# One mixer, two 512-token tiles: taking the first half of a hybrid backbone tile by tile

## The chip, the cores and the metric

The kernel runs on all eight cores of one Trainium2 chip. The batch is split over the cores: each core computes 4 prompt sequences of 256 tokens and 1 sample sequence of 1024 tokens with all weights, and the cores do not talk to each other. The metric is the device time of the slowest core in microseconds (us); lower is better. Matmul operands are bf16 and accumulation is f32. The weights lie in memory as f32 and are turned into bf16 by the DMA that loads them.

## The reference

Two layers with a hidden width of 1024. Each has a mixer and then a SwiGLU feed-forward network (FFN) of width 2816; both are fed by an RMSNorm whose scale and shift come from a small matmul of a condition vector (adaLN), and both end in a gated residual. Layer 0's mixer is a recurrent one, layer 1's is a token-mixing MLP that the change does not touch.

```
mod  = silu(cond) @ mod_w + mod_b        # 6 vectors: shift, scale, gate for mixer and for FFN
h    = rmsnorm(x) * g * (1 + mod[1]) + mod[0]
xx, y = split(h @ w_in);  y = gelu(y);  xx = conv4(xx) + b       # width 1024 each
r  = sigmoid(xx @ ga_w[z] + ga_b[z]);  i = sigmoid(xx @ gx_w[z] + gx_b[z])   # z = forward, backward
a  = exp(-8 r softplus(-lam));  bx = sqrt(1 - a^2) * (i * xx)
s_t = a_t s_{t-1} + bx_t                 # scan over tokens, forward and backward
x += mod[2] * (((s_fwd + s_bwd) * y) @ w_out)
h  = rmsnorm(x) * g' * (1 + mod[4]) + mod[3]
x += mod[5] * ((silu(h @ w_gate) * (h @ w_up)) @ w_down)
```

The prompt's scans start at zero for each sequence of 256 tokens, and their last states are an output. The sample's scans start from given states and run over all 1024 tokens.

## The kernel before

A core's 2048 tokens are four tiles of 512: tiles 0 and 1 are the prompt (the first half), tiles 2 and 3 the sample (the second half). `x_fm` holds the residual stream with features on the partitions (8 blocks of 128 features by 2048 tokens, f32), `h` the normed input in bf16, `MS` the mixer's gated output of a half, and `FS` the FFN's inner activations of a half, for a group of at most 8 blocks of 128 of the 22. So the FFN of a half goes in three groups (`FGROUPS`): gate and up matmuls of the group into `FS`, then the down matmuls, added to `x_fm` on VectorE (DVE) by `resid`. All weights pass through rings of buffers in SBUF: `ringF` (4 slots of 512 KB) and `ringM` (3 slots of 256 KB).

The order of the work is not written by hand. Each call records a task with its engine, its dependencies (through the `Res` of each buffer), a duration and a priority (`P.prio`, lower goes first). `schedule` (line 180) lays all tasks out in time with these durations, a table switch of `SWP`, and `DMA_RATE` for the transfers. What comes out is a fixed order of instructions for each engine, and at run time each engine goes through its list in order, waiting on semaphores. The DMAs of weights are issued by GpSimd (POOL) in such a list too, those of `x_fm` and the outputs by SyncE (SP).

The start: `load_x(0)` and 8 pieces of the condition matmul's weights (`mod_piece(0, 0, kc)`, 1 MB each in memory, 512 KB in SBUF), which give shift and scale of layer 0's first norm; then `load_x(1)`, which waits for `P.lastmm`, and the norms of tiles 0 and 1. `norm_stats` squares a tile on ScalarE (ACT), sums with 8 matmuls against ones, and takes Ln and Exp on ACT; `norm_apply` does 8 pairs of a DVE and an ACT instruction.

The recurrent mixer `lru(0, ...)` (line 588) loops over 8 blocks `c` of 128 features. For each block it loads the two blocks of `w_in` and the gate weights, makes 4 diagonal matrices `dcv` for the convolution on DVE, and does both tiles' `wy` matmuls with a gelu into `MS` first; then, for tile 0 and then tile 1, 8 `wx` matmuls, 4 for the convolution and 4 for the gates, 4 tanh, 2 exp, 2 squares and 2 square roots on ACT, and the products, scans and sums on DVE. One block of one tile needs a set of buffers (`LSet`); there are three, the third one in `FS`. Exp, gelu and sqrt need different tables of ACT, and tanh goes with exp or with gelu (`SETS`).

After the 8 blocks `out_proj_tl` (128 matmuls for the two tiles) and the FFN norms of tiles 0 and 1 follow. Then `ffn(0, 0)` is the work of low priority on the tensor engine (PE), while the second half's mixer `lru(1, ...)`, which takes both tiles at once in 1024 wide instructions with one set of buffers, goes beside it with a higher priority. Tiles 2 and 3 were loaded and normed during the first half's mixer (`load_x(tt, extra=A["_hold"])`, after its fourth block). Layer 0 ends with `ffn(0, 1)`, and then comes layer 1.

## Time and profile before

| | |
|---|---|
| time, median of 3 runs | 1594.59 us (1594.46 to 1595.69) |
| time of the profiled execution | 1595.31 us |
| its span, slowest core (core 5) | 1593.7 us |
| spans of the eight cores | 1586.6 to 1593.7 us |
| PE busy | 1423.1 us (89%) |
| DVE busy | 892.3 us (56%) |
| ACT busy | 631.3 us (40%) |
| POOL busy | 189.4 us (12%) |
| granted TensorE clock, mean of core 5 | 0.950 |

The span goes from the first to the last instruction of a core, and the profiled execution's own time has 1.6 us more. A busy share is an average over stages that differ, so the table alone does not say what bounds any one of them.

### The profile page before, as it was taken

How to read it: one execution, taken by the hardware profiler on the slowest of the kernel's cores; microseconds unless marked ns; L12 is line 12 of the kernel's file. 1: busy time of each engine (PE TensorE's matmuls, PEld its weight loads, DVE VectorE, ACT ScalarE, POOL GpSimd, SP SyncE). 2: the span in 40 equal slices, each digit the busy share in tenths (PEclk: the TensorE clock that was granted, in tenths of full speed). 3: DMA queues.
4: the chain of work that ended last, by engine and by line, in shares of the span. 5: the costliest groups of instructions: out<-in, count | busy, mean ns of one | idle time of the engine just before them, and what ended most of it. 6: DMA issues, size and time to landing. Idle time of an engine off the chain costs nothing.

```text
span 1593.7 us, 19372 instructions; the slowest of 8 cores (1586.6 to 1593.7 us)
## 1 busy us (share of the span) xinstructions
PE 1423.1 (89%) x6592; PEld 623.9 (39%) x6592; DVE 892.3 (56%) x1323; ACT 631.3 (40%) x870; POOL 189.4 (12%) x345
## 2 busy tenths in 40 slices
PE   1376837699999999999999999999999999999996
PEld 0022313243444344444444444444444444444442
DVE  0249766557778665554773364617756445544445
ACT  2479983755575615352103121641124014101013
POOL 3012131011101011001111110011100000000000
PEclk9578967799999999999999999999999999999998
DMA  9976510355743474454363683543333445744433
GB/s 177 191 115 105 119 33 14 57 89 94 119 67 61 69 120 69 71 86 74 67 107 65 114 139 57 83 60 53 54 47 66 81 72 98 160 80 71 77 60 123
DMA packets 49906, 138.00 MB, mean 87 GB/s; under 512 B 5010, under 2 KB 7186, under 8 KB 49812
## 3 DMA queue, kind: packets, MB, share of 16 engines
q0 software_dynamic: 41008, 119.82, 46.6%
q1 hardware_dynamic: 8804, 16.96, 3.4%
q8 instruction: 55, 0.90, 0.2%
q14 instruction: 39, 0.32, 0.1%
HBM read 248.14 MB, written 8.42 MB: 161 GB/s over the span
## 4 chain that ended last, share of the span: by engine, by line
PE 78%; ACT 6%; issue 5%; DMA 5%; DVE 4%; DVEq 0%; ACTq 0%; SPq 0%; POOLq 0%
PE pb L107 78%; DMA x_fm<-xin 3%; ACT reg L102 2%; DMA ringF<-modw 2%; ACT L102 2%; ACT h L102 1%; DVE x_fm L109 1%; DVE reg L113 1%; DVE reg L112 1%; DVE reg L111 1%; DMA ringF<-ffn_d 1%; DMA ringF<-ffn_u 0%; DVE MS L109 0%; ACT MS L102 0%; ACT FS L102 0%
## 5 line engine op out<-in xcount | busy, mean ns | idle before, releaser
L107 PE MATMUL pb<-h,ringF 128*128 128x512 bf16 x2816 | 629.7, 382 | 16.0 <-ACT rstd L102 8.7
L107 PEld LDWEIGHTS pb<-h,ringF 128*128 128x128 bf16 x2816 | 273.0, 98 | 351.6 <-issue 34.0
L107 PE MATMUL pb<-FS,ringF 128*128 128x512 bf16 x1408 | 315.1, 381 | 5.1 <-DVE FS L112 3.0
L109 DVE SCALAR_TENSOR_TENSOR x_fm<-pb,modT,x_fm 128x512 f32<-128x512 f32 x256 | 191.4, 750 | 186.0 <-PE pb L107 185.6
L102 ACT ACTIVATE tff<-pb 128x512 f32<-128x512 f32 x176 | 105.0, 597 | 438.2 <-PE pb L107 437.8
L109 DVE SCALAR_TENSOR_TENSOR tff<-tff,pb 128x512 f32<-128x512 f32 x176 | 120.7, 686 | 193.9 <-ACT tff L102 193.9
L107 PEld LDWEIGHTS pb<-FS,ringF 128*128 128x128 bf16 x1408 | 136.5, 98 | 172.4 <-issue 13.6
L107 PE MATMUL pb<-h,ringM 128*128 128x512 bf16 x656 | 155.4, 391 | 13.7 <-ACT h L102 9.4
L112 DVE TENSOR_TENSOR FS<-tff,pb 128x512 bf16<-128x512 f32 x176 | 120.7, 686 | 76.1 <-PE pb L107 74.2
L102 ACT ACTIVATE h<-x_fm 128x1024 bf16<-128x1024 f32 x80 | 83.2, 1054 | 199.0 <-DVE x_fm L109 197.6
L102 ACT ACT_TABLE_LOAD x74 | 94.9, 1283 | 56.8 <-PE pb L107 33.8
L109 DVE SCALAR_TENSOR_TENSOR tmpn<-x_fm,amod,rstd 128x512 f32<-128x512 f32 x128 | 91.7, 748 | 32.6 <-ACT rstd L102 20.0
L102 ACT ACTIVATE h<-tmpn,modT 128x512 bf16<-128x512 f32 x128 | 87.3, 715 | 53.5 <-DVE tmpn L109 53.4
L107 PEld LDWEIGHTS pb<-h,ringM 128*128 128x128 bf16 x656 | 64.6, 100 | 95.4 <-issue 23.9
L107 PE MATMUL pb<-reg 128*128 128x512 bf16 (+1 forms) x344 | 70.4, 332 | 28.3 <-ACT FS L102 15.9
L102 ACT ACTIVATE reg<-pb,dcol 128x512 f32<-128x512 f32 x108 | 67.5, 689 | 53.4 <-PE pb L107 53.1
L107 PE MATMUL pb<-MS,ringM 128*128 128x512 bf16 x384 | 84.8, 379 | 0.0
L107 PE MATMUL pb<-h,onesB 128*128 128x512 bf16 x160 | 43.5, 427 | 44.4 <-DVE dcol L111 30.3
L112 DVE TENSOR_TENSOR reg<-reg 128x1024 f32<-128x1024 f32 (+1 forms) x73 | 70.1, 977 | 8.9 <-ACT reg L102 8.6
L106 POOL DMA_DIRECT2D ringF<-ffn_g x44 | 23.4, 532 | 340.2 <-PE pb L107 334.7
L107 PE MATMUL pb<-reg,h 128*128 128x512 bf16 x256 | 60.5, 379 | 0.0
L102 ACT ACTIVATE reg<-reg 128x512 f32<-128x512 f32 (+1 forms) x76 | 58.5, 807 | 0.2
(97 smaller groups left out, 926.9 us busy)
## 6 DMA issues: line engine op xcount, KB each, us to landing
ringF<-modw POOLq DMA_DIRECT2D x44, 512.0 KB, 7.7
...
x_fm<-xin SPq DMA_DIRECT2D x4, 2048.0 KB, 22.5
...
```

The lines of the kernel that those rows point to most:

```text
L102: "activation": lambda e, a, k: e.activation(*a, **k),
L106: "dma_start": lambda e, a, k: e.dma_start(*a, **k),
L107: "matmul": lambda e, a, k: e.matmul(*a, **k),
L109: "scalar_tensor_tensor": lambda e, a, k: e.scalar_tensor_tensor(*a, **k),
L111: "tensor_scalar": lambda e, a, k: e.tensor_scalar(*a, **k),
L112: "tensor_tensor": lambda e, a, k: e.tensor_tensor(*a, **k),
L113: "tensor_tensor_scan": lambda e, a, k: e.tensor_tensor_scan(*a, **k),
```

## The change

The first half's mixer is done for tile 0 alone, then for tile 1. Tile 0's `out_proj`, its FFN norm and the first FFN group (8 of 22 blocks, tile 0 only) are recorded ahead of tile 1's mixer, at their own priorities (`ep` for the group's DVE and ACT work); the first group is done for tile 1 alone after that (`segs`). So that both passes find their weights, the `w_in` blocks for `wx`, the gate weights and half of the blocks for `wy` are kept in the part of `x_fm` that belongs to tiles 2 and 3 (`wsrc_a`, `keep`); the other `wy` blocks are loaded twice. Tiles 2 and 3 are therefore loaded only after the last reader of the kept weights (`kw`). The first FFN group's weights are loaded twice as well, once for each tile.

Tile 0's mixer takes its blocks in pairs: on ACT all tanh of a pair come before its exps, all squares before its square roots, and the gelus of the next pair after them. It has four sets of buffers, one of them in the `h` of tiles 2 and 3 and one in `FS`; tile 1's mixer uses three and is not paired. `dcv` is made once for each block and tile. `norm_first` multiplies tile 0 by its reciprocal norm before the condition matmul is done, and applies scale and shift afterwards, 6 blocks on DVE and 2 on ACT. The small table load `pcol` has its own resource (`PC`) and no longer waits for the memsets. `load_x(1)` waits for a piece of the second group of condition weights, and these pieces use 3 slots. Some of the planner's durations are changed too.

```diff
-SWP = 12.0
+SWP = 8.0
 TABLE_US = 1.28
-DMA_RATE = 250e3
...
-        return self._add(eng, [fn], rd, wr, extra, 0.9 if eng == "pool" else 0.1, prio, None, nbytes, dsem)
+    def split(self, fns, rds, rd, wr, prio=None):
+        for i, f in enumerate(fns):
+            self._add("pe", [f], list(rd) + [rds[i]], wr if i == 0 or i == len(fns) - 1 else [], (), 0.216, prio)
+
+    def dma(self, eng, dsem, fn, rd=(), wr=(), extra=(), nbytes=0, prio=None, slack=0.0):
...
+                pick.finish = max(pipe, clock[e]) + 1.5 + pick.slack
             else:
...
+    ringH = Ring(P, ringF.slots[0:3])
+    ringT = Ring(P, [("rt%d" % i, tff[:, i, :].bitcast(BF16), TFF[i]) for i in (1, 2, 3)] + ringM.slots)
     rot = {"n": 0, "t": 0, "s": 0}
...
-    P.dma("sp", "setup", lambda e: e.dma_start(out=pcol[:], in_=A["d_ptab"]), wr=[CONST], nbytes=139264)
+    PC = Res()
+    P.dma("sp", "setup", lambda e: e.dma_start(out=pcol[:], in_=A["d_ptab"]), wr=[PC], nbytes=139264)
...
+        wv, wres = ring.load(desc, 1 << 20, prio=prio, slack=4.0 if l == 0 and G > 0 else 0.0)
...
-        if kc == 5:
+        if l == 0 and G == 1 and kc == 0:
             P.lastmm = P.tasks[-1]
...
+    xh = FS[:].rearrange("p a b -> p (a b)").bitcast(F32).rearrange("p (k n) -> p k n", n=TT)
+
+    def norm_first(tt):
+        g, u = tt // 2, tt % 2
+        for kc in range(KC):
+            P.op("dve", lambda e: e.tensor_tensor(out=xh[:, kc, :], in0=x_fm[:, kc, tsl(tt)], in1=rstd[:, u, :], op=ALU.mult),
+                 rd=[XR[(kc, tt)], RSTD[u]], wr=[XH[kc]], dur=0.69)
+        for kc in range(KC):
+            if kc % 3 == 2:
+                P.op("act", lambda e: e.activation(out=h[:, kc, tsl(tt)], in_=xh[:, kc, :], func=AF.Identity,
+                                                   bias=modT[:, 0, kc, g:g + 1], scale=amod[:, 0, 0, kc, g:g + 1]),
+                     rd=[XH[kc], MODR[0][0]], wr=[HR[(kc, tt)]], dur=0.8)
+            else:
+                P.op("dve", lambda e: e.tensor_scalar(out=h[:, kc, tsl(tt)], in0=xh[:, kc, :], scalar1=amod[:, 0, 0, kc, g:g + 1],
+                                                      scalar2=modT[:, 0, kc, g:g + 1], op0=ALU.mult, op1=ALU.add),
+                     rd=[XH[kc], MODR[0][0]], wr=[HR[(kc, tt)]], dur=0.45)
...
 
-    def out_proj(l, key, hf, gb):
...
+            wv, wres = w128(key, m * 128, ring)
+            for tt in tts:
                 b = gb()
...
-                        rd=[wres] + [MSR[(kc, tl)] for kc in range(KC)], wr=[BANK[b]])
...
         mods = list(mods)
-        first = [True]
...
-                    for tl, tt in enumerate(tts):
+                    for tl in tls:
+                        tt = 2 * hf + tl
...
-                             rd=[BANK[bs[0]]], wr=[TFF[ti]], dur=0.6, prio=1, func="tanh")
...
+    FSF = FS[:].rearrange("p a b -> p (a b)").bitcast(F32)
+
+    def half(i):
+        sl = slice(i * TT, (i + 1) * TT)
+        return LSet(xr[:, i * 518:(i + 1) * 518], xcb[:, sl], [t[:, sl] for t in T1 + T2 + T3] + [xc[:, sl]])
+
+    SETA = [(half(0), [LR[0]]), (half(1), [LR[1]]),
+            (LSet(A["xr2"][:], h[:, 7, HT:HT + TT], [h[:, k, HT:2 * HT].bitcast(F32) for k in range(7)]), [LR[2]]),
+            (LSet(FSF[:, 3584:3843].bitcast(BF16), h[:, 7, HT + TT:2 * HT], [FSF[:, k * TT:(k + 1) * TT] for k in range(7)]), [LR[3]])]
+    SETB = [(LSet(xr, xcb, T1 + T2 + T3 + [xc]), [LR[0], LR[1]])]
...
+
+    def keep(name, key, c0, dst, res):
+        P.dma("pool", name, lambda e: e.dma_start(out=dst, in_=A[key][c0]), wr=[res], nbytes=1 << 19)
+        return dst.rearrange("p (kc n) -> p kc n", n=128), res
+
+    def wsrc_a(c):
+        if c not in kept:
+            r = list(keep("kx%d" % c, "d_lru_w_in", c, x_fm[:, c, 2 * TT:3 * TT].bitcast(BF16), KX[c]))
+            gwv = gw_load(c, x_fm[:, c // 2, 3 * TT:4 * TT].bitcast(BF16)[:, c % 2 * 512:(c % 2 + 1) * 512], "kg%d" % c, KG[c])
+            r += list(keep("ky%d" % c, "d_lru_w_in", 8 + c, x_fm[:, 4 + c, 3 * TT:4 * TT].bitcast(BF16), KY[c])) if c < 4 else [None, None]
+            kept[c] = r + [gwv, KG[c]]
+        r = list(kept[c])
+        if c >= 4:
+            r[2:4] = w128("d_lru_w_in", 1024 + c * 128, ringM)
+        return r
+
+    def lru(tts, sets, gbf, gbg, gby, wsrc, npair, hold_ms=(), hold_set=None, first=False):
+        seqd = len(tts) == 1
...
+        last_sqrt = []
+        for c0 in range(0, KC, npair):
+            st = []
+            tanhs, sqs, sqrts = [], [], []
+            for c in range(c0, c0 + npair):
...
+                wx, wxres, wy, wyres, gwv, gwres = wsrc(c)
+                for kk in range(4):
+                    P.op("dve", lambda e: e.tensor_scalar(out=dcv[:, u, kk, :], in0=identF[:], scalar1=col(R_CONVW(kk, c)),
+                                                          scalar2=None, op0=ALU.mult), rd=[CONST], wr=[DCV[u]], dur=0.21)
+                xs3 = S.xr.rearrange("p (s w) -> p s w", w=259) if seqd else None
+                for i, tt in enumerate(tts):
...
-                    P.group([(lambda e, kc=kc: e.matmul(banks[b], lhsT=wx[:, kc, :], rhs=h[:, kc, tsl(2 * hf + tl)], start=(kc == 0),
-                                                        stop=(kc == KC - 1))) for kc in range(KC)],
-                            rd=[wxres] + [HR[(kc, 2 * hf + tl)] for kc in range(KC)], wr=[BANK[b]])
...
+                    fns = [(lambda e, kc=kc: e.matmul(banks[b], lhsT=wx[:, kc, :], rhs=h[:, kc, tsl(tt)], start=(kc == 0),
+                                                      stop=(kc == KC - 1))) for kc in range(KC)]
+                    if first and c == 0:
+                        P.split(fns, [HR[(kc, tt)] for kc in range(KC)], [wxres], [BANK[b]])
+                    else:
+                        P.group(fns, rd=[wxres] + [HR[(kc, tt)] for kc in range(KC)], wr=[BANK[b]])
...
+                for i, tt in enumerate(tts):
+                    b = gby()
+                    P.group([(lambda e, kc=kc: e.matmul(banks[b], lhsT=wy[:, kc, :], rhs=h[:, kc, tsl(tt)],
+                                                        start=(kc == 0), stop=(kc == KC - 1))) for kc in range(KC)],
+                            rd=[wyres] + [HR[(kc, tt)] for kc in range(KC)], wr=[BANK[b]])
+                    P.op("act", lambda e: e.activation(out=MS[:, c, tsl(tt % 2)], in_=banks[b], func=AF.Gelu_apprx_tanh),
+                         rd=[BANK[b]], wr=[MSR[(c, tt % 2)]], extra=list(hold_ms) + last_sqrt, dur=0.6, func="gelu")
...
+                            tanhs.append(P.op("act", lambda e: e.activation(out=dst[:, isl], in_=banks[b], func=AF.Tanh,
+                                                                            bias=dcol[:, bc + z * 8 + c:bc + z * 8 + c + 1], scale=0.5),
+                                              rd=[BANK[b], CONST], wr=[dstR[i]], func="tanh"))
+            for (c, S, rxc, r1, r2, r3) in st:
+                for z in range(2):
                     nsp = dcol[:, NSP4 + z * 8 + c:NSP4 + z * 8 + c + 1]
                     P.op("act", lambda e: e.activation(out=S.T1[z], in_=S.T1[z], func=AF.Exp, bias=nsp, scale=nsp),
...
+                         rd=[CONST], wr=r1[z], extra=tanhs if npair > 1 else (), dur=0.39 + 0.43 * w, func="exp")
+                    sqs.append(P.op("act", lambda e: e.activation(out=S.T2[z], in_=S.T1[z], func=AF.Square), rd=r1[z], wr=r2[z],
...
-                    P.op("act", lambda e: e.activation(out=S.T2[z], in_=S.T2[z], func=AF.Sqrt, bias=1.0, scale=-1.0),
-                         wr=r2[z], dur=0.15 + 0.45 * w, func="sqrt")
+                    sqrts.append(P.op("act", lambda e: e.activation(out=S.T2[z], in_=S.T2[z], func=AF.Sqrt, bias=1.0, scale=-1.0),
+                                      wr=r2[z], extra=sqs if npair > 1 else (), dur=0.18 + 0.44 * w, func="sqrt"))
...
+            last_sqrt = sqrts if npair > 1 else []
...
-    load_x(1, extra=[P.lastmm])
-    norm_stats(1, B0)
-    for tt in (0, 1):
-        norm_apply(0, 0, tt)
+    norm_first(0)
     P.prio = 1
-    hold_ms.extend(snapshot([sl[2] for sl in ringG.slots[4:]]))
-    lru(0, Banks([2, 3]), Banks([1, 4, 5, 6]), Banks([0]), ringP)
-    hold_ms.clear()
-    fsA = snapshot(LR[2].all())
+    P.op("pool", lambda e: e.memset(SETA[3][0].xr, 0.0), wr=[LR[3].xr], extra=snapshot(XH), dur=0.5)
+    lru((0,), SETA, Banks([2, 3]), Banks([1, 4, 5, 6]), Banks([0]), wsrc_a, 2, hold_ms=snapshot([sl[2] for sl in ringG.slots[4:]]),
+        hold_set=(3, snapshot(XH)), first=True)
     for G in (1, 2):
         for kc in range(KC):
-            mod_piece(0, G, kc, prio=2)
-    out_proj_tl(0, "d_lru_w_out", 0, BM)
-    for tt in (0, 1):
-        norm_tile(0, 1, tt, BM)
-    P.prio = 2
-    BX = Banks([0, 1, 2])
+            mod_piece(0, G, kc, prio=2, ring=ringH)
+    load_x(1, extra=[P.lastmm])
+    norm_tile(0, 0, 1, BM)
+    P.prio = 0.5
+    out_proj(0, "d_lru_w_out", (0,), BF, ringT)
+    norm_tile(0, 1, 0, BF)
+    P.prio = 1
+    ffn(0, 0, extra=snapshot(LR[3].all()), segs=((0, (0,)),), ep=1.5)
+    lru((1,), SETA[0:3], BM, BM, BM, wsrc_a, 1)
+    A["_st"] = P.dma("sp", "stout", lambda e: e.dma_start(out=A["d_stout"], in_=stfm[:].rearrange("p c s z -> p (c s z)")),
+                     rd=[STR], nbytes=32768)
+    P.prio = 0.5
+    out_proj(0, "d_lru_w_out", (1,), BF, ringM)
+    norm_tile(0, 1, 1, BF)
+    P.prio = 1
+    kw = snapshot(KX + KG + KY)
     for tt in (2, 3):
-        load_x(tt, extra=A["_hold"])
+        load_x(tt, extra=kw)
+    hB = snapshot(LR[2].all() + LR[3].all())
     for tt in (2, 3):
-        norm_tile(0, 0, tt, BX)
-    P.prio = 1
-    lru(1, BM, BM, BM, ringM)
-    out_proj(0, "d_lru_w_out", 1, BM)
+        norm_tile(0, 0, tt, BM, extra=hB)
+    lru((2, 3), SETB, BM, BM, BM, wsrc_b, 1)
+    out_proj(0, "d_lru_w_out", (2, 3), BM, ringM)
     for tt in (2, 3):
         norm_tile(0, 1, tt, BM)
     cm_setup(BM)
-    ffn(0, 0, extra=fsA, mods=[(1, 0, kc) for kc in range(KC)])
+    ffn(0, 0, segs=((0, (1,)), (1, (0, 1)), (2, (0, 1))), mods=[(1, 0, kc) for kc in range(KC)])
     ffn(0, 1, mods=[(1, G, kc) for G in (1, 2) for kc in range(KC)])
```

## Rows read from the trace of the kernel before

**Rows 1.** The cores: span, mean granted clock.

```profile
core 5: 1593.7 us, clock 0.950
```

**Rows 2.** The page's busy times and its 40 slices of 39.8 us.

```profile
PE 1423.1 (89%) x6592; PEld 623.9 (39%) x6592; DVE 892.3 (56%) x1323; ACT 631.3 (40%) x870; POOL 189.4 (12%) x345
...
PE   1376837699999999999999999999999999999996
...
PEclk9578967799999999999999999999999999999998
```

**Rows 3.** Windows, core 5: stretch, length, each engine's busy us, clock, DMA.

```profile
0.00:48.00 48.00, 6.12 (x45) 2.33 (x46) 9.27 (x24) 14.12 (x20) 13.46 (x34) 0.92 0.98 185
48.00:95.00 47.00, 19.89 (x68) 5.34 (x68) 12.20 (x19) 24.32 (x31) 4.22 (x8) 0.50 0.94 161
95.00:254.00 159.00, 101.60 (x413) 39.08 (x414) 122.81 (x234) 136.63 (x198) 42.54 (x60) 0.79 0.47 83
254.00:304.00 50.00, 37.58 (x157) 15.55 (x156) 26.30 (x38) 24.07 (x31) 3.12 (x7) 0.84 0.35 54
304.00:676.00 372.00, 357.74 (x1653) 159.11 (x1654) 251.82 (x322) 199.36 (x256) 40.52 (x77) 0.98 0.50 81
676.00:1594.00 918.00, 900.19 (x4260) 402.51 (x4258) 469.86 (x689) 232.81 (x336) 85.59 (x160) 0.99 0.47 82
```

**Rows 4.** Timeline of PE, the start: start, us, instruction, idle before, releaser.

```profile
37.17 0.40 PE L107 MATMUL pb<-MS,condT 128*32 128x512 bf16 x4 [1.77 <-DMA MS<-modw]
...
47.96 3.57 PE L107 MATMUL pb<-h,ringM 128*128 128x512 bf16 x8 [8.81 <-ACT h L102]
...
95.57 3.25 PE L107 MATMUL pb<-h,ringM 128*128 128x512 bf16 x8 [0.57 <-ACT h L102]
```

**Rows 5.** Waits of PE from 40 to 254 us: total, times, longest.

```profile
PE pb L107 <- ACT MS L102: 25.5, 5, 11.9
...
PE pb L107 <- ACT FS L102: 15.9, 2, 14.6
```

**Rows 6.** Timeline of PE around the first half's output projection.

```profile
253.70 30.28 PE L107 MATMUL pb<-MS,ringF 128*128 128x512 bf16 x128 [10.15 <-DVE reg L108]
...
297.50 3.57 PE L107 MATMUL pb<-h,ringF 128*128 128x512 bf16 x8 [8.65 <-ACT rstd L102]
303.98 11.74 PE L107 MATMUL pb<-h,ringF 128*128 128x512 bf16 x40 [2.92 <-DVE tff L109]
...
320.12 3.62 PE L107 MATMUL pb<-h,ringM 128*128 128x512 bf16 x16
```

**Rows 7.** Windows: the first half's mixer and the norm of tile 0.

```profile
40.00:254.00 214.00, 121.52 (x481) 44.49 (x482) 140.86 (x263) 166.50 (x236) 46.76 (x68) 0.72 0.59 106
```

**Rows 8.** Groups by shape from 40 to 254 us: busy, mean ns, idle before.

```profile
L102 ACT ACT_TABLE_LOAD x30 | 38.5, 1283 | 13.5 <-PE pb L107 12.9
...
L102 ACT ACTIVATE h<-x_fm 128x1024 bf16<-128x1024 f32 x12 | 11.7, 1042 | 1.3 <-DMA x_fm<-xin 1.3
L102 ACT ACTIVATE h<-tmpn,modT 128x512 bf16<-128x512 f32 x16 | 10.8, 716 | 6.9 <-DVE tmpn L109 6.9
...
L111 DVE TENSOR_SCALAR reg<-identF,pcol 128x128 bf16<-128x128 f32 x32 | 9.0, 282 | 1.1
```

**Rows 9.** The page's groups: residual adds and the FFN's last product.

```profile
L109 DVE SCALAR_TENSOR_TENSOR x_fm<-pb,modT,x_fm 128x512 f32<-128x512 f32 x256 | 191.4, 750 | 186.0 <-PE pb L107 185.6
...
L112 DVE TENSOR_TENSOR FS<-tff,pb 128x512 bf16<-128x512 f32 x176 | 120.7, 686 | 76.1 <-PE pb L107 74.2
```

**Rows 10.** DMA from 40 to 80 us: packets, MB, share of 16 engines.

```profile
q0 software_dynamic: 1950, 5.54, 86.1%
```

**Rows 11.** The page's DMA issues: KB each, us to landing.

```profile
x_fm<-xin SPq DMA_DIRECT2D x4, 2048.0 KB, 22.5
```

**Rows 12.** Timeline of PE: second half's output projection, end of the first FFN.

```profile
570.15 10.52 PE L107 MATMUL pb<-MS,ringM 128*128 128x512 bf16 x48
...
653.77 21.36 PE L107 MATMUL pb<-FS,ringF 128*128 128x512 bf16 x96
```

194 lines of the change are left out of this document (74 added, 120 removed).

## The prediction

> **What bounds the kernel now.** I read four views: the page's slices, windows by stage, PE's waits in the weak stage, and PE's timeline at the stage's ends. The cores lie close together, so one die does not set the end [rows 1]. PE is busy in 9 tenths or more of nearly every slice from the ninth on, and the holes are in the first eight [rows 2]. The windows say it in us. From 676 us on, PE issues 4260 matmuls in 918 us, 0.2155 us each; that is its pace, and I use it as the price of a matmul. From 304 to 676 us the 1653 matmuls would need 356 of 372 us. Before 304 us there are some 680 matmuls, not half of what that time could take [rows 3]. So some 150 us are lost ahead of 304 us, and hardly any behind. A change of order can win only there.
>
> Three losses make it up. (1) Tile 0 is normed and the first `wy` group runs at 47.96 us, but block 0 then wants tile 1, whose `wy` starts at 95.57 us, after a late load and its norm [rows 4]. In these 47 us PE has 19.9 us of work, DVE 12.2 and ACT 24.3, at a clock of 0.50 [rows 3]: the lower level, 1.2 GHz. (2) From 95 to 254 us ACT is busy 136.6 us (86%) and DVE 122.8 us (77%), PE 101.6 us [rows 3]. PE waits for gelus and for the gates' tanh [rows 5], so this stage is bound by ACT and DVE together. (3) The output projection runs alone from 253.70 to 283.98 us, the FFN's first matmul comes at 297.50 us and its flow at 303.98 us [rows 6].
>
> **The change part by part.** The plan is to find when tile 1's mixer ends, and to add the rest of the kernel.
>
> *Start.* The early norm takes scale and shift off the path: the last condition matmul is at 37.17 us and stays there (it waits for its DMA [rows 4]), and `h` could be ready some 5 us before 47.96. But `out_proj`'s first three blocks have priority 0.5 and free slots, so they go into POOL's list ahead of the first `w_in` block. A cast load moves 5.54 MB in 86.1% of 40 us [rows 10], or 161 bytes per ns: 1.6 us for each 256 KB block, 4.9 us for three. I take 46 us for the start (43 to 50). `pcol` ahead of x on SP brings the sum of squares forward, but not the condition weights: nothing.
>
> *DVE.* In 40 to 254 us it works 140.9 us [rows 7], and some 5 us of the last scans follow. To do before tile 1's mixer ends: 32 more `dcv` at 0.282, 9.0 us [rows 8]; tile 0's 8 residual adds at 0.750, 6.0; its FFN norm, 8 at about the same 0.75, 6.0; the FFN group, 16 products at 0.686 and 8 residual adds, 17.0 [rows 9]. The early norm saves about 3. Sum 181 us.
>
> *ACT.* 166.5 us [rows 7], less 8 squares of tiles 2 and 3 that now come later (8.3), plus tile 0's FFN norm (4 at 1.042, 8 at 0.716, Ln, Exp and two table loads at 1.283: 13.8) and 8 tanh at about 0.6 (4.8): 177 us. The table loads were 30, about 6 of them for norms [rows 8], so 1.5 for a block and tile; a pair needs 3 loads for two, again 1.5. I count pairing as nothing on tile 0, and take nothing for tile 1 either, up to 12 loads (15 us) more.
>
> The row has 1.283 us for a table load, and all 13.5 us of idle time before them is waiting, 12.9 of it for PE [rows 8]. The Trainium skill, "ScalarE: Activation LUTs", section "What ACT_TABLE_LOAD costs", adds a drain of about 1.38 us to each switch, 2.66 us in all. By it 12 loads more would be 32 us in place of 15; the trace does not show the drain, and nothing here uses it.
>
> *Mixer's end.* At the old shares of 95 to 254 us, ACT's 177 us take 206 us (at 86%) and DVE's 181 us take 236 us (at 77%). DVE had no need to be denser then; with up to four sets and tile 0's work beside tile 1's it has more to choose from. I take 85%, 214 us, so 260 us. Bounds: 93% on both, 242 us; the old 77% of DVE, 282 us.
>
> *After it.* 64 matmuls of `out_proj` take half of the old 30.28, 15.1 us; from there to the first FFN matmul 13.5 us, as before (283.98 to 297.50) [rows 6]. FFN of tile 1 starts at 260 + 15.1 + 13.5 = 288.6 us. In the old kernel 1593.7 - 304.0 = 1289.7 us followed, plus 8 matmuls that had run (1.7 us) [rows 6]. Less tile 0's first group: 8 x 2 x 8 = 128 matmuls and 64 of the down projection, 192 x 0.2155 = 41.4 us, now hidden beside tile 1's mixer, where PE has 24 matmuls (5.2 us) per 11 us or so of DVE. Plus 16 sums of squares of tiles 2 and 3 that move behind (3.4 us).
>
> *DMA.* A 512 KB piece is 3.26 us at 161 bytes per ns [rows 10]. The first group for one tile needs 12 of them, 39 us, for 41 us of PE: just enough. Tile 1's pass also carries all 8 condition pieces of layer 1: 20 pieces, 65 us, for 44 us of PE. Second-half mixer work fills most of the gap once it has begun; four slots are filled ahead. I take 7 us lost (0 to 21).
>
> 161 bytes per ns written are 322 read, as the source is f32 [rows 10]. The Trainium skill, "DMA: Bandwidth & Descriptors", section "Bandwidth", gives a core about 358 GB/s when its neighbour streams too; by that 20 pieces would take 59 us, and the loss would be 1 us in place of 7.
>
> *Second-half mixer.* It used to start at 320.12 us [rows 6] and reach `out_proj` at 570.15 [rows 12], 250 us, with one set of buffers. Its x is now requested after the last kept weights are read, about 10 us before 260, and takes 22.5 us [rows 11]: 273 us, then two norms of about 13.5 us of ACT each, so 300 us. It then reaches `out_proj` at 550, and with 28 us of matmuls and 16 us of norm is done at 594. `ffn(0, 0)`, the work that covers it, ended at 653.77 + 21.36 = 675.1 us [rows 12]; it now ends at 288.6 + (675.1 - 304.0) - 41.4 + 3.4 + 7 = 629 us. So 35 us of cover are left, and a delay up to that costs nothing. Beyond it each us of delay is one at the end.
>
> Sum: 288.6 + 1289.7 + 1.7 - 41.4 + 3.4 + 7 = 1549.0 us of span. The profiled execution had 1.6 us beside its span and was 0.7 us over the median: 1550 us.
>
> **The rivals.** *The stage is dense.* ACT and DVE both at 93%, no DMA loss: 18 + 7 us less, 1525 us. For it: two tiles' chains and more sets. Against: both engines at 93% need a perfect order, and DVE had 77%. Chance 0.13.
>
> *The group is not hidden, or the stage stays at DVE's old share.* The FFN group has priority 5 on PE and 1.5 elsewhere, and its weights come behind 16 condition pieces (52 us). If it ends up after tile 1's mixer, it fills the 13.5 us of the norm and costs 28: 1578 us. At 77% of DVE the mixer ends 22 us later: 1572 us. Chance 0.27, 1565 to 1590 us.
>
> *The second-half mixer sets the end.* Its x waits for the last kept weight, then shares DMA with 20 pieces, and its norms share ACT with tile 1's. If its first `wx` comes at 300 + d, the end moves by d - 35 us. The gain is gone from d = 80 us on, a start later than 380 us; x behind all 20 pieces (65 us) and norms twice as slow (27 us) would give d = 92 and 1607 us. Against: the pieces wait for ring slots, so x will not stand behind all of them. Chance 0.05.
>
> *No gain:* gains and losses cancel within 0.2% (3 us, about what a measurement of this kernel can tell from none). Chance 0.02.
>
> **Numbers.** Forecast 1550 us, chance 0.53 for 1532 to 1565. Dense 0.13, late 0.27, equal 0.02, slower 0.05: faster 0.93, same 0.02, slower 0.05. The range of 8 in 10 cuts half of the dense case and the far end of the late ones: 1518 to 1584 us.
>
> **What would show it.** Start: first `wx` at 43 to 50 us and clock at its upper level soon after. Mixer: no 47 us hole; last product into `MS` for tile 1 at 242 to 282 us; DVE near 85% from 50 us to there. Group: `FS` matmuls of the down projection inside that stretch. After it: tile 1's FFN from about 289 us. DMA: PE waits for `ringF` between 290 and 360 us of 0 to 21 us. Second half: first `wx` about 300 us, `out_proj` about 550 us, and no hole of PE before its FFN starts, around 630 us. Wrong it would be if PE waits for x of tiles 2 and 3 for tens of us, if POOL's list puts the group's weights late, or if pairing leaves ACT idle between phases.

## The result and the profile after

The kernel before took 1595.14 us beside it (median of 4), the changed one 1581.28 us (median of 3); the ratio is 0.9912, 95% interval 0.9892 to 0.9931. One more run of the changed kernel stood at 1848 us with one die at a clock of 0.80 and is left out, as such runs are of all ratios below. So the change gives 14 us (11 to 17). The forecast was 1550 us, a gain of 45: the sign was right, and the time lies in the range of 8 in 10 (1518 to 1584 us), but outside that of the forecast itself (1532 to 1565 us), and more than two thirds of the gain did not come. The profiled execution took 1580.48 us, its slowest core 1578.9 us.

The cores, for [rows 1]; then the page's busy times and slices, for [rows 2]:

```profile
core 5: 1578.9 us, clock 0.964
```

```profile
PE 1425.9 (90%) x6592; PEld 625.4 (40%) x6592; DVE 899.3 (57%) x1361; ACT 638.0 (40%) x871; POOL 204.2 (13%) x373
...
PE   0755898569999999999999999999999999999996
```

PE's weak slices are now the first nine, with a new dip in the eighth and ninth (276 to 355 us). Windows of the changed kernel by stage (length, busy time and count of each engine, clock, DMA), for [rows 3, 7]:

```profile
54.00:153.00 99.00, 62.61 (x248) 22.66 (x247) 75.11 (x149) 79.92 (x115) 23.13 (x32) 0.78 0.78 138
153.00:171.00 18.00, 17.57 (x76) 6.80 (x77) 7.52 (x11) 5.67 (x7) 4.53 (x9) 0.84 0.92 143
171.00:283.00 112.00, 93.66 (x409) 38.94 (x408) 91.06 (x175) 94.67 (x130) 21.88 (x35) 0.95 0.56 101
54.00:283.00 229.00, 173.85 (x732) 68.40 (x732) 173.68 (x334) 180.26 (x251) 49.54 (x75) 0.87 0.68 120
283.00:334.00 51.00, 26.13 (x88) 9.52 (x88) 12.07 (x17) 21.22 (x25) 4.27 (x8) 0.77 0.50 101
334.00:676.00 342.00, 331.67 (x1535) 148.01 (x1536) 240.69 (x307) 204.83 (x261) 41.50 (x78) 0.98 0.56 91
```

Tile 0's mixer runs from 54 to 153 us and tile 1's from 171 to 283 us. DVE does 173.7 us of work in 54 to 283 us and ACT 180.3; with DVE's 7 us from 42 to 54 us that is the demand of 181 and 177 us that the prediction had added up. But the stretch took 229 us, not 214: DVE is busy 76% of it, not 85%. Windows of 12 us in the same kernel show where the rest is:

```profile
54.00:66.00 12.00, 10.99 (x33) 3.89 (x33) 4.70 (x12) 3.10 (x5) 0.53 (x1) 0.62 1.03 158
66.00:78.00 12.00, 11.61 (x54) 4.95 (x52) 8.37 (x19) 7.84 (x13) 0.00 (x0) 1.00 1.08 176
...
114.00:126.00 12.00, 3.66 (x10) 1.19 (x10) 4.37 (x14) 10.74 (x16) 0.72 (x2) 0.51 0.69 132
...
150.00:162.00 12.00, 9.35 (x38) 3.04 (x38) 6.99 (x11) 5.70 (x8) 4.09 (x6) 0.64 0.84 135
162.00:174.00 12.00, 12.00 (x60) 5.06 (x61) 4.96 (x7) 3.17 (x3) 2.86 (x6) 1.00 1.05 154
174.00:186.00 12.00, 8.77 (x37) 3.37 (x35) 6.20 (x16) 9.01 (x13) 0.83 (x2) 0.86 0.81 142
186.00:198.00 12.00, 8.92 (x33) 3.27 (x32) 8.54 (x20) 10.53 (x17) 0.00 (x0) 0.86 0.00 1
198.00:210.00 12.00, 9.99 (x46) 4.26 (x45) 9.85 (x18) 9.86 (x14) 2.51 (x5) 1.00 0.38 61
...
258.00:270.00 12.00, 11.57 (x53) 4.89 (x51) 10.85 (x19) 11.32 (x17) 3.74 (x6) 1.00 0.52 88
```

Where several blocks are under way DVE has 10 to 12 us of 12. Of its 55 idle us, 42 lie in three places: 54 to 78 us, where the first blocks fill the pipeline (10.9); 114 to 126 us (7.6); and 150 to 210 us, where tile 0 ends and tile 1 begins (23.5). Outside them DVE is at 90%.

The hole at 114 to 126 us is no fill but the norm of tile 1, in ACT's timeline of the changed kernel:

```profile
119.72 3.90 ACT L102 ACTIVATE h<-x_fm 128x1024 bf16<-128x1024 f32 x4 [1.21 <-DMA x_fm<-xin]
```

These squares stand in ACT's list ahead of tile 0's next gelu and square roots. PE waits 8.34 us for them with tile 1's sum of squares (123.77 us), and DVE waits 8.24 us for the square roots (127.58 us).

At the junction, PE's timeline of the changed kernel:

```profile
153.43 3.57 PE L107 MATMUL pb<-MS,tff 128*128 128x512 bf16 x8 [2.65 <-DVE MS L109]
...
171.00 1.89 PE L107 MATMUL pb<-h,x_fm 128*128 128x512 bf16 x8
```

ACT wrote the last block of tile 1's `h` at 155.6 to 156.3 us, but tile 0's `out_proj` (priority 0.5) stands ahead of tile 1's first `wx`, which runs at 171.00 us.

The end of the mixer, for [rows 6], in PE's timeline and then ACT's of the changed kernel:

```profile
283.02 7.95 PE L107 MATMUL pb<-MS,ringM 128*128 128x512 bf16 x24 [3.62 <-DVE MS L109]
291.81 1.89 PE L107 MATMUL pb<-h,onesB 128*128 128x512 bf16 x8 [0.84 <-ACT h L102]
304.27 3.57 PE L107 MATMUL pb<-h,onesB 128*128 128x512 bf16 x8 [10.58 <-ACT h L102]
307.64 5.93 PE L107 MATMUL pb<-MS,ringM 128*128 128x512 bf16 x24
315.26 1.89 PE L107 MATMUL pb<-MS,ringM 128*128 128x512 bf16 x8 [1.70 <-DMA ringM<-lru_w_out]
318.04 1.89 PE L107 MATMUL pb<-MS,ringM 128*128 128x512 bf16 x8 [0.89 <-DVE x_fm L109]
322.08 3.22 PE L107 MATMUL pb<-h,onesB 128*128 128x512 bf16 x8 [2.15 <-ACT h L102]
334.40 10.88 PE L107 MATMUL pb<-h,ringF 128*128 128x512 bf16 x38 [9.11 <-ACT h L102]
```

```profile
287.77 4.84 ACT L102 ACTIVATE h<-x_fm 128x1024 bf16<-128x1024 f32 x5 [10.27 <-DMA x_fm<-xin]
300.23 3.90 ACT L102 ACTIVATE h<-x_fm 128x1024 bf16<-128x1024 f32 x4 [7.62 <-DMA x_fm<-xin]
```

After three blocks of tile 1's `out_proj` PE's list has the sums of squares of tiles 2 and 3 (291.81 and 304.27 us). They need x, which was requested at about 271 us and landed at about 287 and 300 us; the five blocks behind wait with them. From the mixer's end (282.8 us) to the FFN of tile 1 it is 51.6 us, where 28.6 were forecast.

The start, for [rows 4], in PE's timeline, ACT's and that of SP's queue, and DMA's rate in 40 slices of 1 to 40 us:

```profile
39.98 3.57 PE L107 MATMUL pb<-h,onesB 128*128 128x512 bf16 x8 [24.51 <-ACT h L102]
...
53.83 3.60 PE L107 MATMUL pb<-h,x_fm 128*128 128x512 bf16 x8 [1.93 <-DVE h L111]
```

```profile
35.94 3.90 ACT L102 ACTIVATE h<-x_fm 128x1024 bf16<-128x1024 f32 x4 [26.12 <-DMA x_fm<-xin]
```

```profile
1.06 0.39 SPq L106 DMA_DIRECT2D pcol<-ptab  x1
1.51 269.91 SPq L106 DMA_DIRECT2D x_fm<-xin  x4
```

```profile
GB/s 0 147 55 65 166 162 153 168 210 166 187 174 193 181 225 183 214 183 221 202 244 206 166 187 258 206 189 202 200 231 212 200 204 214 172 170 149 174 164 193
```

x of tile 0 is issued 0.44 us later than before, behind `pcol`, and lands at 35.9 us, where the kernel before had it at 21.8 us (issued at 1.07 us; the transfers took 20.7 and 34.3 us). On the eight cores of the profiled execution it is there at 35.0 to 36.3 us, before at 21.8 to 23.3 us. The first `wx` comes at 53.83 us.

### The profile page after: what moved, and what is told of

Same layout as the page of the kernel before. It is cut to its first block, busy times and chain, and to the rows that moved or that the text cites. A ratio compares the mean times of both kernels' runs of the same rounds, so it can differ in the third digit from the quotient of the medians.

```text
span 1578.9 us, 19452 instructions; the slowest of 8 cores (1571.0 to 1578.9 us)
## 1 busy us (share of the span) xinstructions
PE 1425.9 (90%) x6592; PEld 625.4 (40%) x6592; DVE 899.3 (57%) x1361; ACT 638.0 (40%) x871; POOL 204.2 (13%) x373
## 4 chain that ended last, share of the span: by engine, by line
PE 80%; DMA 7%; ACT 5%; DVE 4%; issue 4%; DVEq 0%; SPq 0%; ACTq 0%; POOL 0%; POOLq 0%
PE pb L107 80%; DMA x_fm<-xin 5%; ACT reg L102 2%; ACT h L102 2%; DVE x_fm L109 1%; ACT L102 1%; DVE tmpn L109 1%; DVE reg L113 1%; DMA ringF<-ffn_d 1%; DVE reg L112 0%; DMA ringF<-modw 0%; ACT FS L102 0%; ACT rstd L102 0%; DVE FS L112 0%; DMA ringM<-lru_w_out 0%
## 5 line engine op out<-in xcount | busy, mean ns | idle before, releaser
L107 PE MATMUL pb<-h,ringF 128*128 128x512 bf16 x2816 | 627.5, 381 | 11.2 <-ACT h L102 9.1
L107 PE MATMUL pb<-h,ringM 128*128 128x512 bf16 x576 | 133.4, 386 | 6.1 <-ACT MS L102 4.0
L107 PE MATMUL pb<-MS,ringM 128*128 128x512 bf16 x472 | 107.5, 387 | 6.2 <-DVE MS L109 3.6
L102 ACT ACTIVATE h<-tmpn,modT 128x512 bf16<-128x512 f32 x120 | 82.5, 717 | 51.0 <-DVE tmpn L109 49.7
L109 DVE SCALAR_TENSOR_TENSOR tmpn<-x_fm,amod,rstd 128x512 f32<-128x512 f32 x120 | 86.2, 746 | 20.7 <-ACT rstd L102 10.3
L107 PEld LDWEIGHTS pb<-h,ringM 128*128 128x128 bf16 x576 | 56.3, 99 | 76.6 <-issue 12.7
L107 PEld LDWEIGHTS pb<-MS,ringM 128*128 128x128 bf16 x472 | 46.7, 99 | 65.4 <-issue 12.7
L107 PE MATMUL pb<-h,x_fm 128*128 128x512 bf16 x216 | 59.6, 423 | 11.3 <-ACT reg L102 2.7
L107 PE MATMUL pb<-reg 128*128 128x512 bf16 (+1 forms) x296 | 55.1, 313 | 8.6 <-DVE reg L110 4.1
```

What stands on the lines that cost most here:

```text
L102: "activation": lambda e, a, k: e.activation(*a, **k),
L107: "matmul": lambda e, a, k: e.matmul(*a, **k),
L109: "scalar_tensor_tensor": lambda e, a, k: e.scalar_tensor_tensor(*a, **k),
```

## The experiments

Each ratio is to the kernel before, run on the same chip; "against the change" is the difference to 0.9912, in us of 1595. Two kernels compute another function, as their expectations say, and keep the order of every list of instructions; a third (all_light) joins them. Where a mixer ends is read as the start of its last product into `MS`, on the slowest core of one execution. In the changed kernel the eight cores have it for tile 1 at 279.6 to 283.4 us, so differences of some 4 us between two profiles say little; where the median of the eight cores tells something else, it is given.

**x0_first**: tile 0's x ahead of `pcol` in SP's queue.

```diff
+    P.dma("sp", "xs0", ...x_fm of tile 0...)
     P.dma("sp", "setup", ...pcol...)
...
-    load_x(0)
```

> One edit to the changed kernel: SyncE issues x of tile 0 before the small table pcol, as in the kernel before; the order on the other engines stays the same. Theory A (pcol in front of x makes x share the DMA with the first condition weights from its first byte, and x lands 34 us after its issue in place of 21): x of tile 0 is there at about 22 us and not at 35.9, the first matmul of the mixer comes at 46 to 48 us and not at 53.8, and since ACT and DVE bound what follows, the 6 to 8 us go through to the end: 1574 to 1576 us. Rival B (x is late because GpSimd now issues twice as many weight loads early; pcol has nothing to do with it): x still lands after 33 us and the time stays at 1581 us. Rival C (the start is early but the time is lost again in the wait for tile 1's x): first matmul at 47 us, end within 2 us of 1581.

Ratio 0.9860 (0.9840 to 0.9879), 8.3 us against the change. ACT's timeline has the squares at 24.12 us, PE's the first `wx` at 45.24 us:

```profile
24.12 3.89 ACT L102 ACTIVATE h<-x_fm 128x1024 bf16<-128x1024 f32 x4
```

```profile
45.24 3.60 PE L107 MATMUL pb<-h,x_fm 128*128 128x512 bf16 x8 [1.94 <-DVE h L111]
```

The start moves by 8.6 us and the end with it. `pcol` ahead of x was not free: theory A holds, with x there at 21.6 to 22.8 us on all cores.

**hold_x23** and **six_slots**: the two ways to get the sums of tiles 2 and 3 out from under tile 1's `out_proj`. The first requests their x after its last matmul; the second gives its weights six slots in place of three, so that more blocks are ready ahead of the sums.

```diff
-    kw = snapshot(KX + KG + KY)
+    kw = snapshot(KX + KG + KY) + [last matmul of out_proj(1)]
```

```diff
-    out_proj(0, "d_lru_w_out", (1,), BF, ringM)
+    out_proj(0, "d_lru_w_out", (1,), BF, ringT)
```

> One edit to the changed kernel: x of tiles 2 and 3 is requested only after the last matmul of tile 1's output projection, so their squares and sums stand behind it in every list and their 4 MB do not share the DMA with its weights. Theory A (the 51 us from the end of tile 1's mixer to its FFN are long because the sums for tiles 2 and 3 stand inside the projection in PE's list and wait there for x): the projection runs through, from about 283 to 303 us, and tile 1's FFN starts at about 318 and not at 334 us; the second half's mixer starts 15 to 20 us later, which its cover pays for; the time is 1566 to 1572 us. Rival B (the three ring slots of the projection's weights set its pace): it still takes 35 us, the FFN starts after 330 us, the time is 1580 us or more, since x also comes later.

> One edit to the changed kernel: tile 1's output projection takes its weights through six slots (three more in the FFN's scratch buffer) in place of three. Theory A (sums for tiles 2 and 3 waiting for x break the projection): six of its eight blocks now stand ahead of these sums and two behind; x still lands at about 300 us, so PE waits there as before, and only the ring's part goes: FFN of tile 1 at 322 to 328 us, 1570 to 1576 us. Rival B (the three slots set the pace alone): the whole projection ends at about 302 us, FFN at 316 us, 1563 to 1567 us. If neither bounds, 1581 us.

Ratios 0.9880 (0.9864 to 0.9897), 5.1 us, and 0.9870 (0.9850 to 0.9889), 6.7 us. PE's timeline of six_slots, then of hold_x23:

```profile
282.89 1.89 PE L107 MATMUL pb<-MS,tff 128*128 128x512 bf16 x8 [3.74 <-DVE MS L109]
284.62 5.34 PE L107 MATMUL pb<-MS,ringM 128*128 128x512 bf16 x24
289.80 3.62 PE L107 MATMUL pb<-MS,tff 128*128 128x512 bf16 x16
293.25 1.89 PE L107 MATMUL pb<-h,onesB 128*128 128x512 bf16 x8
305.91 3.57 PE L107 MATMUL pb<-h,onesB 128*128 128x512 bf16 x8 [10.77 <-ACT h L102]
...
327.23 3.15 PE L107 MATMUL pb<-h,ringF 128*128 128x512 bf16 x7 [9.10 <-ACT h L102]
```

```profile
305.02 3.57 PE L107 MATMUL pb<-h,onesB 128*128 128x512 bf16 x8 [2.15 <-ACT h L102]
321.54 3.57 PE L107 MATMUL pb<-h,onesB 128*128 128x512 bf16 x8 [12.95 <-ACT h L102]
324.90 5.44 PE L107 MATMUL pb<-h,ringF 128*128 128x512 bf16 x23
```

In hold_x23 the projection and its norm run through at once, but the sum of tile 2 now stands between them and the FFN, and waits 12.95 us for its x. In six_slots six blocks run before tile 3's sum, two after it. The tail, 51.6 us in the changed kernel, is 44.6 us in six_slots and 41.7 in hold_x23. The latter gives some of it back: tile 3's sum (1.9 us) now lies inside the FFN, and PE is idle 11.8 us from 325 to 676 us, where the changed kernel has 10.3 us from 334 to 676. Its second half does not start 15 to 20 us later, as its expectation had it: the first `wx` comes at 344.83 us (347.27 in the changed kernel). Some 13 to 16 us over the forecast's 28.6 stay: the wait for x, in one place of PE's list or another.

**x0_first_six_slots**: both.

> Both edits that gained: x of tile 0 ahead of pcol on SyncE, and six slots for the weights of tile 1's output projection. Theory A (the two lie in different stages and add): x0 first gave 0.5% and six slots 0.4%, so 1565 to 1569 us. Rival B (the earlier start is eaten, because x of tiles 2 and 3 is the last to arrive ahead of tile 1's FFN in either): 1572 to 1574 us.

Ratio 0.9827 (0.9808 to 0.9846), 13.6 us against the change; the parts alone gave 8.3 and 6.7, 15.0 together. Within the intervals they add up.

**group_after**: tile 0's FFN group is not recorded ahead of tile 1's mixer; the first group is done for both tiles behind it.

```diff
-    ffn(0, 0, extra=snapshot(LR[3].all()), segs=((0, (0,)),), ep=1.5)
+    fsA = snapshot(LR[3].all())
...
-    ffn(0, 0, segs=((0, (1,)), (1, (0, 1)), (2, (0, 1))), mods=...)
+    ffn(0, 0, extra=fsA, mods=...)
```

> Undoes the part with the FFN group: tile 0's first FFN group is not done ahead of tile 1's mixer; the first group is done for both tiles at once after it, as in the kernel before, and its weights are loaded once. Everything else is as in the changed kernel. Theory A (the group is hidden beside tile 1's mixer and is what the change earns): tile 1's mixer ends some 10 to 15 us earlier, as 17 us of DVE and 5 us of ACT are out of it, but 41 us of matmuls come back behind: 1600 to 1610 us, slower than the kernel before. Rival B (the group costs ACT and DVE as much as PE gains): 1578 to 1585 us.

Ratio 1.0017 (1.0004 to 1.0030): 16.7 us slower than the change, and no faster than before. The last product into `MS` for tile 1 comes at 274.64 us, 7.4 us earlier, with 192 matmuls and some 17 us of DVE work gone from the stage. PE's first FFN matmul stands 19.0 us behind the mixer's end, for 51.6, as tile 0's matmuls fill the wait for x. Without the hidden group nothing of the gain is left. That does not make the group its only source: unpaired and old_costs below lose 11.2 and 8.5 of the same 14 us, so what the parts are worth does not add up to the gain.

**no_switches**:

```diff
-... func=AF.Exp ... / func=AF.Sqrt ... / func=AF.Gelu_apprx_tanh ...   (in lru)
+... func=AF.Tanh ...
```

> A kernel that computes another function: in the recurrent mixer of all tiles, gelu, exp and sqrt are replaced by tanh, with the same operands, scale and bias. Every instruction stays in its place on every engine, and an ACT instruction takes as long as before; only the table loads between these functions are gone. It measures what the switches cost where they lie. Theory A (the first half's mixer is bound by ACT and DVE about equally, both 76 to 79% busy, and table loads are 49 of ACT's 180 us between 54 and 283 us): the stage loses 25 to 35 us, tile 1's mixer ends at 250 to 258 us, and the time falls to 1550 to 1558 us. Rival B (DVE and the chain through the engines set the pace): the mixer ends within 10 us of 283 us and the time is 1572 us or more.

Ratio 0.9856 (0.9832 to 0.9879), 8.9 us. The group of table loads from 54 to 283 us, changed kernel and then no_switches:

```profile
L102 ACT ACT_TABLE_LOAD x38 | 48.8, 1283 | 12.6 <-PE pb L107 11.9
```

```profile
L102 ACT ACT_TABLE_LOAD x5 | 6.4, 1283 | 8.1 <-PE pb L107 8.1
```

42 us of table loads are gone and the mixer's end comes 6.8 us earlier (275.25 for 282.08; 5.6 by the medians of the eight cores). Nearly all of that is won in tile 0's mixer, whose last product moves from 152.50 to 144.24 us; tile 1's then takes 131.0 us, before 129.6. ACT's load does not set the pace beside the FFN group.

**unpaired** and **paired_tile1**: `npair` 2 to 1 for tile 0, and 1 to 2 for tile 1.

```diff
-    lru((0,), SETA, ..., wsrc_a, 2, hold_ms=...
+    lru((0,), SETA, ..., wsrc_a, 1, hold_ms=...
```

```diff
-    lru((1,), SETA[0:3], BM, BM, BM, wsrc_a, 1)
+    lru((1,), SETA[0:3], BM, BM, BM, wsrc_a, 2)
```

> One edit to the changed kernel: tile 0's mixer takes its blocks one by one, not in pairs. Theory A (pairing gives nothing, as its 15 table loads for 8 blocks are about as many as the old kernel's 1.5 per block and tile, and it makes ACT wait between phases): 1577 to 1584 us. Rival B (pairing saves switches: without it 20 or more loads stand in tile 0's mixer, some 8 us of ACT more): 1586 to 1592 us.

> One edit to the changed kernel: tile 1's mixer takes its blocks in pairs too, with its three sets of buffers. It had 23 table loads for 8 blocks in 112 us. Theory A (switches bind this stage): 12 to 16 loads, the mixer ends 8 to 12 us earlier, 1569 to 1574 us. Rival B (three sets are too few for pairs, so the second block of every other pair waits for a set, and the phases leave DVE idle): the mixer ends later than 283 us, 1582 to 1592 us.

Unpaired has 0.9982 (0.9972 to 0.9992), 11.2 us slower than the change. Its table loads from 54 to 153 us are 14 where the change has 15, as forecast, but tile 0's last product comes at 160.14 us (7.6 later) and tile 1's at 295.08 us (13 later). So both theories miss. What unpaired loses shows in ACT's timeline, to be held against the line at 119.72 us above:

```profile
125.99 3.89 ACT L102 ACTIVATE h<-x_fm 128x1024 bf16<-128x1024 f32 x4 [10.29 <-DMA x_fm<-xin]
```

Up to that wait unpaired is ahead: its first five products into `MS` come 3.6 to 10.1 us before those of the changed kernel (the fifth at 123.24 for 133.36 us). Then ACT waits 10.29 us ahead of tile 1's squares. It came to them at 115.7 us (118.5 in the change), but x, requested at 102.13 us (99.31 in the change), is there only at 126.0 us (119.7); PE waits 14.15 us for the gelu behind the squares. On all eight cores this wait is 7.6 to 10.5 us; in the changed kernel it is 1.2 to 3.2 us on four cores and none on the others. So most of the 11 us goes to where tile 1's norm stands in the lists when its x comes late, and not to the phases of a pair; unpaired with an earlier x was not tried. Tile 1's unchanged mixer takes 5 us longer too, with 26 table loads for 23 (3.8 us of ACT); whether these make the difference is open.

Paired_tile1 has 0.9885 (0.9870 to 0.9901), 4.3 us faster, with 12 loads where 23 were (171 to 283 us, 13 to its end); yet its last product for tile 1 comes at 297.34 us, 15 us later (11 by the medians). It gains in the tail: PE waits 17.67 us for tile 2's squares and x while the last pair still runs on ACT and DVE, tile 2's sum comes at 297.76 us, just as the mixer ends, and tile 3's at 307.32 us after 0.74 us. The FFN starts at 332.97 us.

**thin_columns**:

```diff
-out=dcv[:, u, kk, :], in0=identF[:]
+out=dcv[:, u, kk, 0:8], in0=identF[:, 0:8]      (from tile 0's third block on)
```

> The four diagonal tap matrices of a block are written for 8 of their 128 columns, but in full for the first two blocks of tile 0, in both single-tile mixers (so the convolution of the later blocks uses old columns: it computes another function). All lists of instructions stay as they are; about 56 DVE operations shrink from 0.28 us to some 0.1, about 10 us less of DVE off the chain, as these matrices depend on nothing. Theory A (DVE's demand sets the pace of the mixers, at 76% of 229 us): tile 1's last product into MS comes some 8 to 13 us before 282.1, and the end with it, 1569 to 1574 us. Theory B (the chain of a block together with the fixed order of the lists sets it, and a less loaded DVE only waits more): under 4 us, 1578 to 1582 us.

Ratio 0.9912 (0.9899 to 0.9924): no change. But the edit did not do what it was made for. In groups by shape from 54 to 283 us:

```profile
L111 DVE TENSOR_SCALAR reg<-identF,pcol 128x8 bf16<-128x8 f32 x56 | 12.5, 226 | 1.9
L111 DVE TENSOR_SCALAR reg<-identF,pcol 128x128 bf16<-128x128 f32 x8 | 2.2, 277 | 0.1
```

8 columns cost 226 ns, 128 cost 277: DVE lost 3 us of work, not 10. The last product for tile 1 stands at 287.13 us on the slowest core, 5 us later and not earlier (1.4 us later by the medians), and the run tells little between the theories.

**tile1_first**: tile 0's `out_proj` behind tile 1's first blocks.

```diff
-    P.prio = 0.5
+    P.prio = 1.05
     out_proj(0, "d_lru_w_out", (0,), BF, ringT)
```

> The output projection of tile 0 gets a worse priority than tile 1's mixer (1.05 in place of 0.5) and nothing else changes. In the changed kernel it stands ahead of tile 1's first wx (171.0 us), 15 us after tile 1's last normed block (156.3); in 153 to 171 us DVE works 7.5 and ACT 5.7 us. Theory A (this hole is a term of the missing 15% of the mixer stage, and can be had back): first wx of tile 1 at about 157 us, its last product into MS 6 to 12 us before 282.1, the time 1570 to 1576 us, if tile 0's FFN group still ends beside it. Theory B (the hole only moves: tile 0's projection, norm and FFN group come later and end up after tile 1's mixer, as in the order by the planner's own costs, whose end it puts 9 us later): 1585 to 1593 us, with the FFN's down projection of tile 0 after tile 1's last product.

Ratio 1.0009 (0.9992 to 1.0025), 15.5 us slower. Tile 1's first `wx` comes at 165.17 us, not 157, and its first product into `MS` 13 us earlier than in the change (190.52 for 203.76), but its last one 2 us later (284.14). Tile 0's residual adds, norm and group slide to the back, and the group's down projection stands ahead of tile 1's `out_proj` in PE's timeline:

```profile
277.36 13.91 PE L107 MATMUL pb<-FS,ringF 128*128 128x512 bf16 x56 [4.40 <-DVE reg L108]
291.11 5.34 PE L107 MATMUL pb<-MS,ringM 128*128 128x512 bf16 x24
```

The hole did not go, it moved: tile 0's projection, norm and group have to be done somewhere, and later they have less of tile 1's mixer to lie beside. x has its part here too: ACT waits 7.66 us for tile 1's ahead of its squares, PE 16.70 us with the sum of tile 3 in the tail, and the FFN of tile 1 starts at 351.88 us.

**old_costs**: the planner's old durations, all else of the change kept.

```diff
-SWP = 8.0
+SWP = 12.0
-DMA_RATE = 270e3
+DMA_RATE = 250e3
-... 0.65 if eng == "pool" else 0.4 ...
+... 0.9 if eng == "pool" else 0.1 ...
-... slack=4.0 if l == 0 and G > 0 else 0.0
+... slack=0.0
```

> The planner's costs of the kernel before (12 for SWP, 250 for the DMA rate, 0.9 and 0.1 us for an issue, no slack), with all the rest of the change kept. Theory A (these costs matter little here; the structure makes the gain, as the prediction assumed by giving them no term): within 4 us of the changed kernel, 1578 to 1585 us. Theory B (the order that they give is a good part of the gain): 1590 to 1600 us, with the first wx of tile 0 or the FFN of tile 1 some 10 us later; the planner's own end is 18 us later.

Ratio 0.9965 (0.9953 to 0.9978), 8.5 us slower, between the two. Tile 1's last product is earlier (278.96 us), but the sums of tiles 2 and 3 stand at 299.69 us (after 14.46 us of waiting) and at 309.98 us, and the FFN starts at 344.17 us. More than half of the 14 us gained hangs on these numbers, through the same waits in the tail.

**all_light** and **four_sets_after**, both on group_after:

```diff
 (group_after, with the edits of no_switches and thin_columns)
```

```diff
-    lru((1,), SETA[0:3], BM, BM, BM, wsrc_a, 1)
+    lru((1,), SETA, BM, BM, BM, wsrc_a, 1)
+    fsA = snapshot(LR[3].all())
```

> Three edits that leave the order alone are joined, to ask what is left when no engine of the mixers is loaded: FFN group of tile 0 behind both mixers (group_after), gelu, exp and sqrt of the mixers replaced by tanh (no_switches), and thin diagonal matrices (thin_columns); it computes another function. Against group_after, whose last product into MS for tile 1 stood at 274.6 us. Theory A (inside the flow the stage is bound by demand, and only the fills at its start and between the tiles, 54 to 78, 114 to 126 and 150 to 210 us, are chains; they hold 42 of DVE's 55 idle us): with ACT 40 us and DVE 10 us lighter the dense stretches of some 130 us get shorter by DVE's 10 us and ACT's part of it, last product at 262 to 268 us. Theory B (the chain of a block and the order of the lists set the pace in the flow too): 269 to 275 us. Theory C (demand sets the pace of the whole stage): DVE's 147 us at the old share of 76%, 194 us, so 248 us.

> group_after with a fourth set of buffers for tile 1's mixer, which is free there because the FFN group does not run beside it (that kernel had 1599.3 us, last product for tile 1 at 274.6 us). Theory A (buffers do not limit the flow: the planner's lists start a block only a little ahead of the one before, and the fourth set changes few places): last product 271 to 276 us, time 1596 to 1601 us. Theory B (a block holds its set for some 33 us, and three sets allow one block per 11 us, which is what tile 1 shows: 8 blocks between 171 and 282 us): the pace goes to 8 or 9 us for a block, last product about 258 to 264 us, time 1585 to 1592 us.

DVE's last product into `MS`, all_light and then four_sets_after:

```profile
265.44 0.69 DVE L109 SCALAR_TENSOR_TENSOR MS<-reg,MS 128x512 bf16<-128x512 f32 x1
```

```profile
278.54 0.69 DVE L109 SCALAR_TENSOR_TENSOR MS<-FS,MS 128x512 bf16<-128x512 f32 x1
```

All_light (ratio 0.9958, 0.9929 to 0.9987) ends tile 1's mixer at 265.44 us, 9.2 us ahead of group_after and in the band of theory A. That core is the latest of the eight, and by the medians it is 13.1 us; and the band was worked out with 10 us less for DVE, where thin matrices take only 3. So with less load, ACT's above all, the flow does get shorter, but most of the stage stays: 212 us for 157.8 us of DVE work, 74%. Theory C (248 us) is out. The fourth set (1.0005, 0.9993 to 1.0018) gives nothing: from tile 0's last product to tile 1's it takes 124.0 us, with three sets 123.3. Buffers are not the limit.

**three_edits**: x0_first, six_slots and paired_tile1 together.

> x of tile 0 issued first, six slots for tile 1's output weights, and tile 1's mixer paired. The first two gave 1569.9 us together. Theory A (pairing tile 1 gains because its table loads fall from 23 to 12, and this adds to the others): 1564 to 1567 us. Theory B (its 4 us came from the sums of tiles 2 and 3 standing ahead of the end of the mixer, and six slots have that room already): 1569 to 1575 us.

Ratio 0.9804 (0.9790 to 0.9817), median 1566.6 us: 17.2 us faster than the change, 31 us faster than the kernel before. PE's timeline has tile 2's sum ahead of the projection and tile 3's behind it, at 307.25 us and without a wait, and the FFN at 320.58 us:

```profile
290.03 3.57 PE L107 MATMUL pb<-h,onesB 128*128 128x512 bf16 x8 [17.87 <-ACT h L102]
...
320.58 10.56 PE L107 MATMUL pb<-h,ringF 128*128 128x512 bf16 x40 [9.13 <-ACT h L102]
```

Pairing tile 1 added 3.6 us, close to the 4.3 that it gave alone.

## Why the prediction was right in sign and wrong in size

The sum was 1549.0 us of span; the profile has 1578.9, 29.9 more: +7.8 for the start (53.8 for 46), +15.0 for the mixer stage (229.0 for 214, as tile 1's last product ends at 282.8 us), +23.0 after it (51.6 for 28.6) and -15.9 for the rest (1244.5 for 1260.4).

**Start, 46 us: 53.83.** "`pcol` ahead of x on SP ... nothing" failed. The prediction counted what `pcol` itself brings forward and gave no price to x standing behind it. In fact x landed 14 us later and held the lists. PE's list has the last 24 condition matmuls behind tile 0's sum of squares (39.98 us); they run from 43.48 us on without a wait for their weights, and DVE's eight products with the reciprocal norm (4.9 us) stand ahead of what makes shift and scale. x0_first shows the price: first `wx` at 45.24 us, 8.3 us of the end.

**DVE 181, ACT 177 us of demand: right**, within 1% for DVE and 3% for ACT.

**"I take 85%": failed, 76%.** Seven of the 181 us lay ahead of the stage, so by the prediction's own division the share is 79% (181 over 229), which is the 15 us; of the 174 us inside the stage it is 76%. The share of a flow was laid over a stretch with two starts. A mixer begins with one block's chain: from the first `wx` to the first product into `MS` it is 32.8 us for tile 1 (171.0 to 203.8 us). DVE reached 90% where several blocks were under way, more than was assumed, and 42 idle us lie in the two fills and at 114 to 126 us, in tile 1's norm. The old 77% of 95 to 254 us [rows 3] held one such fill (DVE is idle 11.7 of its first 24 us, and at 82% in the rest); a stage cut in two has two. None of the causes tried holds the term alone: a lighter ACT gave 6.8 us, a stage without the FFN group 7.4, both and thinner matrices 16.6, a fourth set nothing. That the fills are what is missing is read from the windows; no run took one away. How much of them is the chain's own length and how much the order of the lists is not separated: tile1_first brought tile 1's first product forward by 13 us and lost as much again behind it.

**Pairing "as nothing": 11 us** (unpaired), by another way than pairing. The reason given, 1.5 loads for a block either way, was right. What was not costed is the order: without pairs ACT comes to tile 1's squares 2.8 us earlier, x lands 6.3 us later, and ACT waits 10.29 us.

**The planner's costs, no term: 8.5 us** (old_costs). The forecast gave the whole gain to the structure; with the old costs more than half of it is gone.

**"After it" 15.1 + 13.5 us: failed, 51.6.** The change part noted that 16 sums of squares move behind the mixer and priced them at 3.4 us of PE. The step that failed is this price: what they cost was their wait. An instruction of PE whose data is late holds all that is listed behind it, here five blocks of `out_proj` and a norm. "x is requested about 10 us before 260" and "273 us" were worked out, but compared with the second-half mixer alone, not with PE's list. This is the largest of the three misses. hold_x23 and six_slots give back 5 and 7 us of the end. In three_edits the tail is 30.5 us (290.1 to 320.58), close to the forecast, but there tile 1's mixer ends later: the wait for x lies beside it.

**The rest: 1244.5 us for 1260.4.** The 3.4 us of sums were already done at 334 us; the "7 us lost" to DMA did not come (PE waits 0.4 us for ringF between 334 and 676 us); and the windows from 334 to 676 us lose 11 us of PE, not 16 as in 304 to 676 us before [rows 3]. The first `wx` of the second half came at 347.27 us, 47 us later than forecast, more than the 35 us of cover worked out; but the cover had moved too (the first FFN ended at 660.9 us, not 629), and PE stayed full.

**The group hidden beside tile 1's mixer: right.** Its down projection ran from 252.7 us on, inside the stage, and group_after puts its worth at 16.7 us, less than the 41.4 us of its matmuls: 7.4 us go back in a longer mixer, and without the group the wait for x in the tail has work to cover it.

Of the rivals, "the stage stays at DVE's old share" names the mixer stage rightly: it had 77% and tile 1's mixer ending at 282 us, and its band of 1565 to 1590 us (chance 0.27, with the group not hidden) holds the 1581 us. Part of that is luck. The 282 us were a start at 46 and 236 us of mixers, measured are 53.8 and 229; and its 1572 us had neither the 23 us of the tail nor the 16 us that the rest did not cost. Of the signs of being wrong, "if PE waits for x of tiles 2 and 3" is what the trace shows, with 10.6 us and not tens. The forecast's own range is missed by 16 us. Two of its divisions are off by 1 us (181 over 0.77 is 235, and the bound at 93% is 241 us); nothing hangs on them.
